# Evacuating a projection unit, and splitting the next weights, one step later

**Profile.** One profiled execution on the slowest core, in us unless ns is written; L12 is line 12 of the kernel. 1 busy time (PEld: TensorE's weight loads), 2 busy tenths in 40 slices (PEclk: granted clock), 3 DMA queues, 4 the chain that ended last, 5 costly groups with the idle time before them and its releaser, 6 DMA issues. The chain is left out here.

```text
span 7137.2 us, 53536 instructions
## 1 busy us (share of the span) xinstructions
PE 6914.8 (97%) x18658; PEld 4718.7 (66%) x18658; DVE 1622.0 (23%) x2432; ACT 1817.2 (25%) x3158; POOL 1557.6 (22%) x1747
## 2 busy tenths in 40 slices
PE   7988999999899999999989998999999999999998
PEld 4665666666578888888856665666666666555554
DVE  2104545453111232122123331000100011001001
ACT  2102555455133444232311111111111111111110
POOL 3103433332110111000022222222222222222222
PEclk9999999999999999999999999999999998555555
DMA  4112112111100000000033321111111112121211
GB/s 144 69 41 66 54 46 94 45 48 40 62 28 26 17 24 15 21 10 8 4 112 115 115 102 43 51 46 65 53 59 47 65 53 62 56 80 56 71 56 53
DMA packets 421781, 396.38 MB, mean 56 GB/s; under 512 B 20424, under 2 KB 361624, under 8 KB 418232
## 3 DMA queue, kind: packets, MB, share of 16 engines
q1 hardware_dynamic: 410048, 342.28, 15.6%
q10 hardware_dynamic: 11520, 51.38, 1.9%
HBM read 302.51 MB, written 91.08 MB: 55 GB/s over the span
## 5 line engine op out<-in xcount | busy, mean ns | idle before, releaser
L2135 POOL TENSOR_TENSOR ff_w_lo<-ff_raw,ff_w_hi 128x1024 fp32r<-128x1024 f32 x328 | 777.6, 2371 | 2592.2 <-ACT ff_w_hi L2173 2592.2
L102 PE MATMUL ff_bank<-ff_h_hi,ff_w_lo 128*128 128x512 f32 x1408 | 889.2, 632 | 6.0 <-DVE ff_h_lo L2380 4.0
L103 PE MATMUL ff_bank<-ff_h_hi,ff_w_hi 128*128 128x512 f32 x1408 | 889.8, 632 | 0.0
L104 PE MATMUL ff_bank<-ff_h_lo,ff_w_hi 128*128 128x512 f32 x1408 | 888.6, 631 | 0.0
L2173 ACT ACTIVATE ff_w_hi<-ff_raw 128x1024 fp32r<-128x1024 f32 x328 | 345.8, 1054 | 2050.9 <-PE ff_bank L104 1968.8
L1603 PE MATMUL at_ctx<-at_p_t,at_c_nat 128*128 128x128 f32 (+1 forms) x2432 | 643.3, 446 | 6.9 <-ACT at_ctx_t L1717 5.5
L1603 PEld LDWEIGHTS at_ctx<-at_p_t,at_c_nat 128*128 128x128 f32 (+1 forms) x2432 | 582.3, 321 | 73.2 <-issue 47.2
L102 PE MATMUL ff_bank<-ff_w_hi,ff_f 128*128 128x512 f32 x960 | 613.2, 639 | 4.4 <-DVE ff_mixed L2420 4.4
L103 PE MATMUL ff_bank<-ff_w_hi,ff_f 128*128 128x512 f32 x960 | 613.1, 639 | 0.0
L104 PE MATMUL ff_bank<-ff_w_lo,ff_f 128*128 128x512 f32 x960 | 612.8, 638 | 0.0
L102 PEld LDWEIGHTS ff_bank<-ff_h_hi,ff_w_lo 128*128 128x128 f32 x1408 | 370.0, 263 | 244.8 <-issue 194.2
(11 more groups left out here) (341 smaller groups left out, 8662.4 us busy)
## 6 DMA issues: line engine op xcount, KB each, us to landing
ff_raw<-in_w_ff_gate SPq DMA_DIRECT2D x88, 512.0 KB, 3.8
ff_raw<-in_w_ff_up SPq DMA_DIRECT2D x88, 512.0 KB, 3.8
ff_raw<-in_w_ff_down SPq DMA_DIRECT2D x88, 512.0 KB, 3.5
pj_raw<-in_w_in SPq DMA_DIRECT2D x50, 512.0 KB, 4.3
proj<-se_row SPq DMA_DIRECT2D x96, 256.0 KB, 2.0
ff_f<-proj SPq DMA_DIRECT2D x64, 256.0 KB, 2.9
ff_raw<-in_w_out SPq DMA_DIRECT2D x32, 512.0 KB, 3.5
ln_x<-in_x SPq DMA_DIRECT2D x16, 512.0 KB, 4.5
```

Source lines behind the costliest of these rows:

```text
L102: pe.matmul(out, lhs_lo, rhs_hi, start=start, stop=False)
L103: pe.matmul(out, lhs_hi, rhs_hi, start=False, stop=False)
L104: return pe.matmul(out, lhs_hi, rhs_lo, start=False, stop=stop)
L2135: pool.tensor_tensor(w_lo[u][:, :], raw[u][:, :], f32(w_hi[u][:, :]), ALU.subtract).then_inc(lo_ready[u], 1)
```

**Timings so far.**

- median of three: 4123.16 us
- the three executions: 7139.39, 4119.43, 4123.16 us
- the profiled execution's own time: 7139.39 us
- its span: 7137.2 us
- TensorE busy, whole span: 6914.8 us (97%)
- ScalarE, VectorE, GpSimd busy: 1817.2, 1622.0, 1557.6 us
- first matmul into `se_acc`, last evacuation: 465.7 us, 1894.2 us

**Computes.**

```
proj = h @ w_in                       # gates get a sigmoid later: sigmoid(gates + b_gate)
k_idx = layer_norm(ki, k_idx_g, k_idx_b); c_kv = rms_norm(cb, kv_norm_g)
rel = relu(einsum('bqhd,bsd->bqhs', qi, k_idx))
score = einsum('bqh,bqhs->bqs', w_idx, rel)     # hidden keys: -inf
top_val, top_idx = lax.top_k(score, 256)
...
mix = (sigmoid(gA) * y_a + sigmoid(gB) * y_b) @ w_out
```

**Patch.** ScalarE evacuates units of step n - 2 instead of n - 1, and does so between the two halves of its step rather than behind them; the high part now stands behind `high_keys`. GpSimd computes the low parts for units of step n - 3 instead of n - 2. Behind the loop ScalarE evacuates what the last two steps left.

```diff
@@ gpsimd
                         part_a(n, 0)
-                        low_parts(n - 2, [0])
+                        low_parts(n - 3, [0])
                         part_b(n, 0)
-                        low_parts(n - 2, [1])
+                        low_parts(n - 3, [1])
                         part_a(n, 1)
-                        low_parts(n - 2, [2])
+                        low_parts(n - 3, [2])
                         part_b(n, 1)
-                        low_parts(n - 2, [3])
+                        low_parts(n - 3, [3])
@@ scalar
                         part_b(n, 0)
                         for b in range(index_blocks(m + 1))[:1]:
                             rectify(m + 1, b)
+                        for u in units_in(n - 2):
+                            k = UNITS[u][2]
+                            evacuate(u)
+                            if 0 < u <= NK:
+                                high_keys(u - 1)
+                            if u == LAST_OF_LOAD[k] and k + 2 < len(LOADS):
+                                high_part(k + 2)
                         part_b(n, 1)
                         for b in range(index_blocks(m + 1))[1:]:
                             rectify(m + 1, b)
-                        for u in units_in(n - 1):
-                            k = UNITS[u][2]
-                            evacuate(u)
-                            if u == LAST_OF_LOAD[k] and k + 2 < len(LOADS):
-                                high_part(k + 2)
-                            if 0 < u <= NK:
-                                high_keys(u - 1)
...
-                    for u in units_in(LAST_STEP):
-                        evacuate(u)
+                    for n in (LAST_STEP - 1, LAST_STEP):
+                        for u in units_in(n):
+                            evacuate(u)
```

**Forecast.** The prediction took ScalarE and VectorE, with the search's round trips through GpSimd, to bound the projecting and searching stage. It summed 4123 - 16 + 6 = 4113 us and predicted 4110 us, 8 times in 10 between 4010 and 4165.

**Outcome.** The edit cost 0.6% of the run time.

The changed kernel takes 4146.44 us (median of six, 4144.0 to 4153.41); the kernel before takes 4122.94 us. The ratio is 1.006 with a 95% interval of 1.0048 to 1.0073: slower, by some 23.5 us, inside the range of the forecast but on the other side of the kernel before from its 4110 us. The ratio leaves out the one execution of the kernel before that took 7139 us.

A forecast was written before the change was run, and what follows sets the result against it.

The forecast's parts named there:

- That TensorE isn't full in a usual execution: Projecting and searching: TensorE's 200 us scaled by 4123/7137 to 116 us, of which ScalarE and VectorE's 105 us are 91%.
- the stage: Where the kernel projects and searches: estimated at 850 to 950 us, set by ScalarE, VectorE and search round trips through GpSimd.
- The gain: Projecting and searching: less standing still for ScalarE and GpSimd gives back about 0.5 us at each of 32 loads, 16 us.
- The count of loads: Loads of weights that follow the first 16 units, taken as 32, each given about 0.5 us back.
- The cost: Key phase: low weights nearer their first use, four quarters of 0.80 us before TensorE at some of 8 loads, about 6 us.
- The strongest way to the other side: Projecting and searching: late low weights stall TensorE half a step at each of 46 loads; at 2 us each, 4215 us.
- The other way out: Projecting and searching: if the coupling through GpSimd costs 3 us a load today, the kernel would take 4020 us.
- Evacuating later: ScalarE evacuates a step later and need not stand still for TensorE, 225.6 and 76.1 us before evacuations in the 7139 us execution.

**Why the prediction was wrong.**

The change makes the kernel 23.5 us slower, and the main cause is that GpSimd computes the low part of the weights one step later. With that alone moved, and ScalarE as before, the kernel took 4147.6 us, and TensorE waited 90.8 us for the low weights, against 5.8 us before. With the low part put back and only ScalarE's part kept, it took 4131.55 us, with 1.2 us of that wait.

**That TensorE isn't full in a usual execution** was right, and what was put in its place only half so. In the 7139 us execution TensorE was busy for 200 of 200 us from 800 to 1000 us; in a 4118 us one it is 167.44 of 200 us, with 166.61 and 162.08 us for VectorE and ScalarE. But the stage was said to be set by ScalarE and VectorE, and over the whole of it TensorE stays the busiest (780.1 us, against 642.5 for VectorE and 626.4 for ScalarE), with what it waits for setting the loss. The stage was put at 850 to 950 us; it is 957 us.

**The gain, 16 us from ScalarE and GpSimd no longer standing still, did not come.** It was guessed down from 400.1 us in which GpSimd waited for the high part in the slow profile, and from ScalarE's waits there. In a 4118 us execution GpSimd's wait is 61.5 us, in 8 waits, and after the change 59.9 us. It is 1.6 us smaller, so there was nothing to scale. ScalarE's standing before evacuations went from 42.3 to 46.2 us, where a fall was expected, and VectorE's wait for candidates of line 712 from 96.3 to 113.9 us. The count of loads was off too: the sum takes 32 behind the first 16 units, and the program has 40.

**The cost, 6 us for low weights that come too late in the key phase, was the term that decided.** The direction was seen and the size missed. It was sized by the length of GpSimd's work, 3.2 us a load, and only for some of 8 loads. TensorE waits at 21 loads, 83.9 us in all, and none of them belongs to the first 16 units: they come at the 23rd to the 89th unit. What counts is when that work is allowed to end. The first piece of load k + 2 follows the last unit of load k by exactly three steps for 33 of the 46 loads, counted from the program's constants, and by two steps for 4. The low part moved from two steps behind to three, with its last quarter at the end of the step. At one unit (the 53rd) it was ready 1.3 us ahead of its use before the change; after it, TensorE stood 8.5 us.

**The strongest way to the other side was named rightly, and its price was not.** It said 46 stalls of 2 us and 4215 us, with no slack in the stage. There were 21 stalls of 4.0 us in the mean; that their sum of 83.9 us is close to its 92 us is luck. And 65.6 us of TensorE's wait for rectified scores went away at the same time (136.5 to 70.9 us). It fell nearly as far, to 79.6 us, with the low part alone moved; that ScalarE gets the scores ready while TensorE stands for weights is the likely reading. Only 19.7 us more of waiting is left, and the last piece is 23.1 us late. The other 3.4 us lie in TensorE's own work, with a granted clock of 0.88 in the mean of the stage against 0.91; that the clock is their cause wasn't tested by itself. The other way out, 4020 us if the coupling costs 3 us a load, doesn't come out of its own count either: 32 loads give 4027 us.

**Not all of the loss is that wait.** At the start of the 19th unit, ahead of the first wait for low weights, the changed kernel is already 6.4 us late, the one with the low part alone moved 7.1 us, and the one with ScalarE's part alone 0.5 us. And with the quarters of the low part computed for the same step as before, but in the second half of GpSimd's step, the kernel took 4143.83 us although that wait was only 17.9 us. So the place of GpSimd's work costs time in another way as well, which these runs don't settle.

**Evacuating later** was taken as harmless. By itself it costs 7 us (4131.55 us against 4124.83), as TensorE then waits 18.6 us for evacuations, against 1.7 us before. The parts don't add up: 7 and 23 us apart make 23.5 together. They part from their sum long before the end of the stage: at the start of the 79th unit the whole change is 24.6 us late, where the low part alone is 26.5 us late and ScalarE's part alone 10.0 us. TensorE's waits for evacuations are 9.1 us in the whole change instead of 18.6 us, which fits an evacuation that is done while TensorE stands for weights. With the evacuation in the middle of the step but only one step behind, six steps of the last tile alone lost 36 us, and the kernel took 4168.18 us.

On two banks in turn the Trainium skill, "Perfetto Trace Analysis", section "Matmuls", says that independent matmul groups should rotate through PSUM banks so that one group's evacuation overlaps the next. The trace agrees: with two banks TensorE waited only 1.7 us for evacuations before the change. An evacuation one step later, by itself, uses up part of that room: TensorE waited 18.6 us.

**What to carry to other kernels.**

In software pipelining, a producer's lag is a budget: count the steps between the point where the buffer comes free and its next first use, and read from a trace how long before that use the last part of the work ends (here 1.3 us, with a step of 9.3 us given away). A wait that looks large in a profile may be an engine that is simply early; moving its work later need not shrink that wait (61.5 to 59.9 us here) and can make the engine that it feeds wait (5.8 to 83.9 us). And take waits from an execution of usual length: those of a profile with another balance of engines can't be scaled.

**What the runs showed of the hardware.**

TensorE's clock falls in a wait. These are stretches of the changed kernel around an 8.49 us wait that ended at 878.28 us (length; busy time of TensorE, its weight loads, VectorE, ScalarE, GpSimd; granted clock; DMA):

```profile
868.00:870.00 2.00, 1.54 (x7) 0.79 (x5) 2.00 (x3) 1.85 (x5) 0.95 (x1) 1.00 0.00 0
870.00:878.00 8.00, 0.00 (x0) 0.00 (x0) 5.62 (x8) 6.59 (x11) 6.46 (x13) 0.72 0.01 2
878.00:880.00 2.00, 1.72 (x4) 1.43 (x5) 1.93 (x4) 1.78 (x4) 1.84 (x2) 0.50 0.33 36
880.00:882.00 2.00, 2.00 (x6) 1.52 (x6) 1.92 (x1) 0.43 (x2) 1.81 (x2) 0.50 0.78 191
882.00:884.00 2.00, 2.00 (x7) 1.57 (x6) 1.46 (x1) 0.00 (x0) 0.55 (x3) 0.54 0.81 289
884.00:886.00 2.00, 2.00 (x11) 1.67 (x10) 1.75 (x5) 1.25 (x3) 1.35 (x3) 1.00 0.03 12
```

The granted clock goes from 1.00 to 0.50, its lower level of 1.2 GHz, while TensorE has nothing to do, and the 12 matmuls of the projection before 883.57 us run at it: all but the first start 0.43 us before the next (878.88, 879.30) where 512 columns otherwise start 0.23 us apart. They take 5.29 us from the first start to the start of the next matmul, where 12 times 0.23 us is 2.8 us, so an estimated 2.5 us come on top of the 8.5 us wait. Over 271 to 1228 us the mean granted clock is 0.91 in the 4118 us execution of the kernel before and 0.88 in the changed kernel. The Trainium skill, "TensorE: Matmul & The Clock Gate", part 1, names two states, 4 of 8 and 8 of 8 clock pulses. The trace agrees: stretches in which the clock doesn't change read 1.00 or 0.50.

In the 7139 us execution the granted clock reads 1.00 over the whole stage (466 to 1896 us), and yet the matmuls of 512 columns take 679 ns in the mean, against 425 ns for the same matmuls in the 4118 us execution. The granted clock alone didn't tell that this execution was unlike the others. The same page of the Trainium skill warns, under its trace caveats in part 1, that clock events in a trace have been seen to be unreliable; the rows here are a case of a reading that doesn't fit the matmuls beside it, but what slowed them stays open.
